# Page loads of a compression stage shared between two issuing engines

**Trace summary.** The page is one execution under the profiler, slowest core; times in us unless marked ns, Lnnn a source line. Parts: engine busy times, 40 slices in busy tenths (PEclk is TensorE's granted clock), DMA queues, the critical chain, the costliest instruction groups (busy, mean ns, idle before and its releaser), DMA issues.

```text
span 1652.7 us, 34044 instructions
## 1 busy us (share of the span) xinstructions
PE 1602.2 (97%) x12915; PEld 1557.6 (94%) x12915; DVE 883.1 (53%) x1550; ACT 556.7 (34%) x841; POOL 173.9 (11%) x331
## 2 busy tenths in 40 slices
PE   8999999997998999999999999999999999999995
PEld 7999999997998989999999999899999999999995
DVE  5977775554444254544443555744534444455675
ACT  4544442211111233343333333543222333333331
POOL 0000100000000000000001362363000000000000
PEclk9999999998999999999999999999999999999998
DMA  8466658667665522223227465566234454577783
GB/s 229 145 193 190 184 152 211 200 203 204 198 193 182 159 81 64 73 68 84 64 64 223 111 169 156 160 153 180 65 105 128 137 144 134 159 212 219 201 243 102
DMA packets 366979, 253.74 MB, mean 154 GB/s; under 512 B 19645, under 2 KB 353091, under 8 KB 366066
## 3 DMA queue, kind: packets, MB, share of 16 engines
q1 hardware_dynamic: 337234, 203.37, 44.2%
q0 software_dynamic: 16320, 43.11, 8.2%
q10 hardware_dynamic: 13312, 5.78, 1.6%
HBM read 230.73 MB, written 30.27 MB: 158 GB/s over the span
## 4 chain that ended last, share of the span: by engine, by line
PE 79%; SPq 11%; DVE 3%; issue 3%; DMA 2%; DVEq 1%; ACT 1%; ACTq 0%
PE bank L822 11%; PE bank L823 10%; PE bank L824 10%; SPq L444 9%; PE bank L929 4%; PE bank L930 4%; PE bank L928 4%; PE bank L1277 4%; PE bank L1278 4%; PE bank L1279 4%; PE bank L838 3%; PE bank L839 3%; PE bank L840 3%; PE bank L1064 2%; PE bank L1136 1%
## 5 line engine op out<-in xcount | busy, mean ns | idle before, releaser
L822 PE MATMUL bank<-xh,wh 128*128 128x260 f32 x1280 | 369.9, 289 | 0.4 <-issue 0.3
L823 PE MATMUL bank<-xl,wh 128*128 128x260 f32 x1280 | 363.5, 284 | 0.0
L824 PE MATMUL bank<-xh,wl 128*128 128x260 f32 x1280 | 363.2, 284 | 0.0
L810 DVE TENSOR_TENSOR wl<-wst,wh 128x2048 fp32r<-128x2048 f32 (+1 forms) x119 | 238.3, 2002 | 159.1 <-ACT wh L805 158.9
L805 ACT ACTIVATE wh<-wst 128x2048 fp32r<-128x2048 f32 (+1 forms) x119 | 200.5, 1685 | 203.7 <-PE bank L824 141.3
L822 PEld LDWEIGHTS bank<-xh,wh 128*128 128x128 f32 x1280 | 243.2, 190 | 2.8 <-issue 2.0
L823 PEld LDWEIGHTS bank<-xl,wh 128*128 128x128 f32 x1280 | 243.2, 190 | 0.0
L824 PEld LDWEIGHTS bank<-xh,wl 128*128 128x128 f32 x1280 | 243.2, 190 | 0.0
L838 PE MATMUL bank<-xh,wh 128*128 128x260 f32 x512 | 154.5, 302 | 0.0
L1277 PE MATMUL bank<-xh,wh 128*128 128x264 f32 (+1 forms) x512 | 147.3, 288 | 0.0
L839 PE MATMUL bank<-xl,wh 128*128 128x260 f32 x512 | 144.5, 282 | 0.0
(11 more groups left out here) (359 smaller groups left out, 3263.7 us busy)
## 6 DMA issues: line engine op xcount, KB each, us to landing
wst<-in_w_in SPq DMA_DIRECT2D x56, 1024.0 KB, 5.9
wst<-in_w_out SPq DMA_DIRECT2D x32, 1024.0 KB, 5.9
wst<-in_w_in SPq DMA_DIRECT2D x40, 512.0 KB, 4.1
stage<-in_cache_cmp_k SPq DMA_DIRECT2D x128, 128.0 KB, 2.6
stage<-in_cache_cmp_v SPq DMA_DIRECT2D x128, 128.0 KB, 2.5
merge_gates<-sig POOLq DMA_DIRECT2D x32, 260.0 KB, 2.3
sig<-merge_gates POOLq DMA_DIRECT2D x32, 260.0 KB, 3.0
wst<-in_w_up_pool SPq DMA_DIRECT2D x16, 512.0 KB, 4.2
```

Of the source, the lines that this page charges most:

```text
L810: dve.tensor_tensor(wl[:, b, 0:k], wst[:, b, 0:k], wh[:, b, 0:k].bitcast(F32), ALU.subtract).then_inc(w_lo[b], 1)
L822: pe.matmul(bank[:, 0:HALF], wh[:, b, k, :], hi[:, rows], start=(at == 0), stop=False)
L823: pe.matmul(bank[:, 0:HALF], wh[:, b, k, :], lo[:, rows], start=False, stop=False)
L824: last = pe.matmul(bank[:, 0:HALF], wl[:, b, k, :], hi[:, rows], start=False, stop=end)
```

**Timings so far.**

- median of 3 runs: 1646.69 us (1645.76 to 1648.02)
- profiled execution, its own time: 1654.17 us
- span of the profiled execution: 1652.7 us
- PE (TensorE matmul) busy: 1602.2 us, 97%
- DVE (VectorE) busy: 883.1 us, 53%
- ACT (ScalarE) busy: 556.7 us, 34%
- POOL (GpSimd) busy: 173.9 us, 11%
- page loads, keys and values: 128 + 128 issues of 128 KB, median 2.6 and 2.5 us from issue to landing

**Reference program.**

```python
def compress(k, pe, w1, w2):
    B, L = k.shape[:2]
    n = L // CMP_BLOCK
    blk = k[:, :n * CMP_BLOCK].reshape(B, n, CMP_BLOCK, N_KV_HEADS, HEAD_DIM) + pe[:, None, :]
    h = jax.nn.silu(jnp.einsum('bnjhd,jde->bnhe', blk, w1))
    return h @ w2
...
    k_cmp = jnp.concatenate([gather_past(c_cmp_k, page_table), kv[:, :, 0]], axis=1)
    v_cmp = jnp.concatenate([gather_past(c_cmp_v, page_table), kv[:, :, 1]], axis=1)
```

**Change tried.** ScalarE issues the pages of slots 2 and 3, SyncE those of slots 0 and 1. ScalarE does so for step n+2 behind the sigmoid of step n. In the value half slots are turned in the order 1, 2, 3, 0. The values' prompt rows go through slot 1 in place of slot 0. The semaphores `spilled`, which GpSimd raised after it had waited for a spill, go; ScalarE and VectorE wait for the spill itself.

```diff
+        def load_pages(eng, regs, n, slot):
+
+            cache = (cache_cmp_k, cache_cmp_v)[n // NB]
+            eng.load(regs, pages[0:1, bass.ds(n % NB * NPG + slot * 4, 4)])
+            for g in range(4):
+                pg = eng.snap(regs[g], min_val=0, max_val=NPHYS - 1)
+                eng.dma_start(stage[:, slot, g, :],
+                              cache[0, bass.ds(pg, 1)].rearrange("o (n j) h d -> j (o n) (h d)", n=4)
+                              ).then_inc(page_in[slot], 16)
...
+        ORDER = ((0, 1, 2, 3), (1, 2, 3, 0))
+
+        def turned_before(n, slot):
+
+            if n == NB and slot == 0:
+                return 4 * NB + 1
+            return 4 * (n - 1) + (n > NB) + ORDER[(n - 1) // NB].index(slot) + 1
...
             for n in range(1, 2 * NB):
                 load_ended(n - 1)
+                for slot in ORDER[n // NB]:
+                    if slot < 2:
+                        reached(sp, page_turned, turned_before(n, slot))
+                        load_pages(sp, regs, n, slot)
                 if n == NB:
-                    for slot in (1, 2, 3, 0):
-                        reached(sp, page_turned, 33 if slot == 0 else 29 + slot)
-                        load_pages(cache_cmp_v, slot * 4, slot, stage, page_in)
                     sp.wait_ge(acc_ready, NB)
                     load_w1_parts(sp, cmp_w1_v, (0, 1))
-                else:
-                    load_sequence((cache_cmp_k, cache_cmp_v)[n // NB], n % NB, 4 * n - 3 if n < NB else 4 * n - 2)
                 if n == NB - 1:
-                    load_prompt(p_cmp_k, 29)
+                    load_prompt(p_cmp_k, 0, 29)
                 if n == 2 * NB - 1:
-                    load_prompt(p_cmp_v, 62)
+                    load_prompt(p_cmp_v, 1, 62)
...
             def spill_unit(b, n, gate):
 
                 pool.wait_ge(evac[b], n + 2)
                 pool.dma_start(gates_dram[gate], sig[:, b, :]).then_inc(spill[b], 16)
-                pool.wait_ge(spill[b], before * 16 + 16)
-                pool.sem_inc(spilled[b], 1)
...
+            page_regs = [act.alloc_register(f"late_page{g}") for g in range(4)]
+            act.wait_ge(small_in, 96)
+            for slot in (2, 3):
+                load_pages(act, page_regs, 0, slot)
             split_hi(act, 0, 2)
...
-                    act.wait_ge(spilled[b], spills(b, n) + 1)
+                    act.wait_ge(spill[b], 16 * spills(b, n))
...
+            def late_pages(n):
+
+                for slot in (2, 3):
+                    act.wait_ge(page_turned, turned_before(n, slot))
+                    load_pages(act, page_regs, n, slot)
+
+            late_pages(1)
             for n in range(2 * NB):
...
                 for k in late_ended(n, True):
                     end_late(k)
+                if n + 2 < 2 * NB:
+                    late_pages(n + 2)
                 reached(act, c2_ready, n + 1)
...
-                    turn_slots(n + 1, (0, 1))
+                    turn_slots(n + 1, ORDER[(n + 1) // NB][0:2])
...
-                    turn_slots(n + 1, (2, 3))
+                    turn_slots(n + 1, ORDER[(n + 1) // NB][2:4])
```

More of the change, by code:

```diff
@@ L213, in build @@
         spill = [sem("spill0"), sem("spill1")]
-        spilled = [sem("spilled0"), sem("spilled1")]
         g_in, o_in, o_out = [sem("g_in0"), sem("g_in1")], [sem("o_in0"), sem("o_in1")], sem("o_out")
@@ L437, in _ @@
             regs = [sp.alloc_register(f"page{g}") for g in range(4)]
[L439 to L446, removed]
             load_unit(1, 0, gate_unit(1), first=True)
@@ L501, in _, with load_prompt @@
             sp.wait_ge(small_in, 96)
[L502 to L510, removed]
+            for slot in range(2):
+                load_pages(sp, regs, 0, slot)
+            def load_prompt(rows, slot, turned):
                 sp.wait_ge(pair_stored, 32 * 2)
@@ L514, in load_prompt @@
                 for g in range(4):
-                    sp.dma_start(stage[:, 0, g, :], rows[0, 0, g * PAGE:(g + 1) * PAGE].rearrange("(n j) h d -> j n (h d)", n=4)
-                                 ).then_inc(page_in[0], 16)
+                    sp.dma_start(stage[:, slot, g, :], rows[0, 0, g * PAGE:(g + 1) * PAGE].rearrange("(n j) h d -> j n (h d)", n=4)
+                                 ).then_inc(page_in[slot], 16)
             def load_late(k):
@@ L666, in spill_gates, with spill_unit @@
                                        sig[:, b, :]).then_inc(spill[b], 16)
-                        pool.wait_ge(spill[b], i * 16 + (spills(b, fills[b]) * 16 + 16))
-                        pool.sem_inc(spilled[b], 1)
-            def spill_unit(b, n, gate, before):
+            def spill_unit(b, n, gate):
                 pool.wait_ge(evac[b], n + 2)
                 pool.dma_start(gates_dram[gate], sig[:, b, :]).then_inc(spill[b], 16)
-                pool.wait_ge(spill[b], before * 16 + 16)
-                pool.sem_inc(spilled[b], 1)
             for gate in range(4):
-                spill_unit(gate % 2, gate // 2, gate, gate // 2)
+                spill_unit(gate % 2, gate // 2, gate)
             pool.sem_inc(phase, 1)
@@ L696, in _ @@
             for b, n, gate in spilled_units():
-                spill_unit(b, n, gate, spills(b, n))
+                spill_unit(b, n, gate)
             stores = 0
             spill_gates(N)
+            for b in range(2):
+                pool.wait_ge(spill[b], 16 * (spills(b, N[b]) + 8))
             barrier(pool, 4)
@@ L1353, in _ @@
             act.sem_inc(c2_evac, 1)
-            for b in range(2):
-                act.sem_inc(spilled[b], 1)
             act.wait_ge(x_tr, KD + 2)
@@ L1407, in _ @@
             sum_hi(0)
-            act.wait_ge(spilled[1], 1)
             out_tile(sig[:, 1, :], 1, 0, T_GA + 1)
@@ L1411, in _ @@
             sum_hi(1)
-            act.wait_ge(spilled[0], 2)
+            act.wait_ge(spill[0], 16)
             out_tile(sig[:, 0, :], 0, 1, T_GA + 2)
@@ L1417, in _ @@
             sum_hi(3)
-            act.wait_ge(spilled[1], 2)
+            act.wait_ge(spill[1], 16)
             out_tile(sig[:, 1, :], 1, 1, T_GA + 3)
@@ L1553, in attention_round @@
                         split_hi(act, 1 - b, m + (N[1 - b] + b), first=True)
-                        act.wait_ge(spilled[b], m + (spills(b, N[b]) + 1))
+                        act.wait_ge(spill[b], m * 16 + 16 * spills(b, N[b]))
                         reached(act, gh_ready, rnd * 4 + (s // 2 + 1))
@@ L1805, in finish @@
                         for b in range(2):
-                            dve.wait_ge(spilled[b], 3)
+                            dve.wait_ge(spill[b], 32)
                     dve.scalar_tensor_tensor(out[:, 1, low], shared[:, 0:HALF], second_bias, evd[:, 2, :], ALU.add, ALU.add
@@ L1871, in turn_prompt @@
             def turn_prompt(n):
-                dve.wait_ge(page_in[0], (9 if n < NB else 18) * 64)
+                slot = n // NB
+                dve.wait_ge(page_in[slot], (9 if n < NB else 17) * 64)
                 for g in range(4):
-                    last = turn_wide(0, g, P + g * 8)
+                    last = turn_wide(slot, g, P + g * 8)
                 last.then_inc(page_turned, 1)
@@ L1913, in _ @@
             dve.wait_ge(new_turned, 1)
-            dve.wait_ge(spilled[0], spills(0, N[0]) + 1)
+            dve.wait_ge(spill[0], 16 * spills(0, N[0]))
             dve.tensor_copy(ksn[:, 0:512], pb[4][0:NB, :])
```

**Effect.** Run time went down by 0.96%.

The changed kernel takes 1630.95 us (median of 4, 1629.32 to 1632.2) against 1646.45 us for the kernel before, a ratio of 0.9904 with a 95% interval of 0.9887 to 0.9921: 15.5 us or 1.0% faster. The profiled execution's span fell from 1652.7 to 1630.1 us, by 22.6 us; that execution of the kernel before took 1654.17 us, 7.7 us above this median. On the two pages TensorE runs the same 12915 matmuls; its busy time fell by 9.7 us, from 1602.2 to 1592.5, at a mean granted clock of 0.989 before and 0.993 after, and the time that it stands by 12.9 us.

What follows compares the result with a forecast made beforehand. TensorE was held to bound the compression stage, fed by pages that SyncE alone issues; 16.7 us of waits + 7 us of clock = 24 us, less about 6 us, gave 1629 us, range 1619 to 1642.

Steps and rivals of the forecast that it cites:

- The bound and the sum: Compression stage: TensorE fed by page loads SyncE alone issues; up to 24 us to be had, about 6 us taken off.
- 16.7 us of waits: Compression stage: TensorE's waits, 6.3 + 5.4 + 5.0 us, counted as time to be had.
- about 7 us of granted clock: Around the second layer's wait after the keys' prompt and at the stage's end: 3.5 + 3.5 us at clock 0.86 and 0.87.
- The deduction: About 6 us taken off: second hidden weights load only after the last key sequence; sequences with ScalarE splits get pages late.
- The other deduction: Part of the 6 us: sequences where ScalarE must first split and evacuate a weight unit get their pages late.
- the order of the slots: First values after the keys' prompt: slot 0, issued last, leaves the pair turned before the hidden product; wait there 5.4 us.
- The spills' shorter path: Compression stage: direct waits for the spills shorten only GpSimd's idle path; no gain counted.
- The rival: Compression: ScalarE stands behind page turns or a full queue, sigmoids and splits late, about 1655 us; slower given 0.06.

**Why the prediction was right.**

**The cause.** SyncE alone issued all 256 page loads of the compression. Its issues, 16 a sequence at 0.73 us from one to the next, came with register loads, weight units and a few longer issues to 14.3 to 14.5 us a sequence of keys. The steps took 14.3 us, and TensorE's work on one takes 13.0 to 13.1 us where nothing holds it up; from 290 to 519 us SyncE did not wait a single time. With half of the issues on ScalarE, and nothing else changed, the kernel took 1630.48 us beside 1652.28 us (ratio 0.9876). With the pages divided between the engines as in the change, but SyncE's pages cut in two, so that it had 16 issues again, it took 1649.08 us beside 1651.53 us (0.998). With SyncE alone on one queue, but one issue for four neighbouring pages at a constant address, it took 1626.62 us beside 1652.28 us (0.9855). With the new order of the slots alone it took 1652.92 us beside 1652.28 us (1.0002). So it is the time that one engine needs for the number of its issues, not the queue, the order or the bytes.

The Trainium skill, in "DMA: Bandwidth & Descriptors", section "Issuing engines are not separate DMA queues", says that issuing on several engines "will only save the time on the sequencer it takes to initiate the DMA, which is usually small relative to the DMA itself". The runs agree with the first half. As to the second half, 0.73 us from one issue to the next is small beside the 2.6 us from issue to landing, and yet it bounded the stage: successive transfers overlapped, and successive issues did not.

**The bound and the sum held.** The forecast was that TensorE is fed too slowly by SyncE, with 16.7 us of waits and about 7 us of granted clock to be had, 24 us, less about 6 us, to 1629 us; 1630.95 us was measured. One size was low: SyncE's issues were put at 13.9 us a sequence, "about as long as" TensorE's work, without the projection's weight unit that SyncE loads after every second sequence; they took 14.3 to 14.5 us beside 13.0. In the profiled executions before and after, the waits fell from 16.7 to 3.1 us, the stretch at the stage's end went from a granted clock of 0.87 to 1.00, and the one after the change from keys to values only from 0.86 to 0.93. The 22.6 us between the two spans come from 5.0 us in the first six steps of keys, 4.7 us in the keys' prompt, 7.3 us from there to the first step of values, 6.8 us in the values' prompt, and 0.3 us before the first step, less 1.6 us in the steps of values between. These are read from the intervals between ScalarE's sigmoids. The sum was taken from an execution 7.5 us above the median that the forecast started from, so up to that much of it was not in the median. Against the four runs of before the gain was 15.5 us; in two later comparisons, with more runs of the kernel before (1646 to 1660 us), it was 21.0 us and, for the division alone, 21.8 us. So the bound and the mechanism are borne out, but that the time came within 2 us of the forecast is partly luck: the gain itself moved by 6 us from one comparison to the next, and the 6 us taken off were only half rightly reasoned.

**The deduction was half right.** The second set of hidden weights was named as a new limit after the last keys. It did become one, through the pages behind it. SyncE issues the next values' pages only after those weights, and the first of these issues, at 396.30 us, took 8.99 us in place of 0.54. VectorE stood 17.6 us for the pages:

```profile
413.04 2.73 DVE L794 STREAM_TRANSPOSE xt<-stage 128x256 f32<-128x256 f32 x8 [17.60 <-DMA stage<-in_cache_cmp_v]
```

The second layer of the first values waited 2.0 us, and the granted clock from 400 to 425 us was 0.93. The step from the first sigmoid of values to the second took 16.3 us, 13.4 us before. The other deduction failed: late splits and evacuations on ScalarE cost next to nothing. With ScalarE issuing 8 pages a step, the later steps of values took 13.7 us each, as they had before, and no TensorE wait ended on a late split for more than 0.2 us (0.8 us in a second profile of the same kernel).

**A step that failed: the order of the slots.** The forecast gave the largest wait, 5.4 us of the second layer, to slot 0 being issued last and to VectorE turning it ahead of the multiplication, and counted the new order as part of the cure. With the order alone the 5.4 us wait went and the kernel took 1652.92 us beside 1652.28 us (ratio 1.0002); TensorE's waits were 17.4 us in all: those for page turns behind the keys' last steps rose from 1.0 to 5.4 us. With the division alone and the old order the wait went too. So the order adds nothing that these runs can see. The spills' shorter path was held to be worth nothing, and with it alone the kernel took 1651.33 us (1.0004).

**The rival.** That ScalarE would stand behind turns or a full queue and give 1655 us did not come about: no execution of the changed kernel took more than 1633.95 us.

**What to carry to other kernels.**

Ask an issuing engine for its own waits: one that never waits over a whole stage, while its consumers wait for its transfers, is the limit, and the time from issue to landing does not show it (here it rose, from 2.6 us for a page of keys to 3.1 and 3.3 us on the two engines, while the kernel became faster). Then count issues times the time from one to the next and set it beside the compute of a step; fewer, larger issues on one engine did as well here as a second engine, where the addresses were constant. While such a limit stands, cures of single waits behind it only move them.

**What the runs showed of the hardware.**

Issues of pages by line (queue, operation, count: shortest, median, longest in ns), first of the changed kernel (keys, and the values on SyncE), then with one issue for four pages, then with SyncE's pages cut in two:

```profile
L305 SPq DMA_DIRECT2D stage<-in_cache_cmp_k x64: 537/538/3768, 269.4 to 361.9; - x64
...
L305 ACTq DMA_DIRECT2D stage<-in_cache_cmp_k x64: 545/546/1157, 272.7 to 371.9; - x64
...
L305 SPq DMA_DIRECT2D stage<-in_cache_cmp_v x64: 537/538/8988, 372.6 to 491.7; - x64
```

```profile
L441 SPq DMA_DIRECT2D stage<-in_cache_cmp_k x32: 367/368/4639, 270.4 to 367.2; - x32
```

```profile
L308 SPq DMA_DIRECT2D stage<-in_cache_cmp_k x128: 539/540/2238, 269.8 to 382.4; - x128
```

A page of 128 KB took 0.54 us on SyncE and 0.55 us on ScalarE with its address in a register; four pages at a constant address took 0.37 us; half a page of 64 KB took 0.54 us, no less than a whole one. These are medians. So the cost went by the issue and not by the bytes, between 64 and 128 KB with the same kind of address, and 512 KB at a constant address took less; cutting transfers in two on the limiting engine cost nearly the whole gain. Single issues took far longer: the 8.99 us above was the first page issue behind the sixteen issues of the second hidden weights, and the issue at that place took 7.40 us in the kernel before, 8.23 us with one issue for four pages and 8.83 us with the pages cut in two. Why it does is not shown.

The kernel before also spreads more than the changed one: 1646 to 1660 us over its 43 executions beside 1627 to 1636 us over 16 with the issues divided (the change twice, the division alone, and the run with register loads added). The granted clock over a whole execution goes with it: 0.988 to 0.991 where the kernel before took 1655 us or more, 0.991 to 0.993 where it took less than 1648 us, and 0.992 to 0.996 with the issues divided.
